# Expert stage: VectorE takes 19 of the last 64 second-table rows, sample rows move ahead of the last sixteen

## The diff under test

VectorE takes 19 rows of the last 64 (`DVE_SLOTS`): every third from the 12th of chunk 14 to the 15th of chunk 15, and every second of the last sixteen but the last two. It waits for each row's landing, multiplies it by the weight column and adds it to `v_sum` in SBUF; the sum is scaled by the gate and added to x apart from the PSUM result. ScalarE builds no diagonals for these rows, TensorE skips them, and their slots come free by a semaphore of their own, `v_added`. The 8 sample rows are gathered and mixed ahead of the last 16 expert rows, so the sample tile is finished before tile 3 (`NORM_TILES`). Variances and normalizations of tiles 0 to 2 stand between VectorE's rows. One semaphore (`cT_ps2`) is merged into another to make room for the new one. The diff without that merge and the new semaphore's declaration:

```diff
@@ -60,7 +60,7 @@
 LAST_FIRST = [TP, 0, 1, 2, 3]
-NORM_TILES = [[0, 1, 2, 3, TP], LAST_FIRST, [0, 1, 2, 3, TP], [0, TP, 1, 2, 3], [0, 1, 2, 3, TP]]
+NORM_TILES = [[0, 1, 2, 3, TP], LAST_FIRST, [0, 1, 2, TP, 3], [0, TP, 1, 2, 3], [0, 1, 2, TP, 3]]
 NORM_BANKS = [[4, 5, 6, 7], [4, 5, 6, 7], [6, 7], [4, 5, 6, 7]]
@@ -74,6 +74,9 @@
+LATE = TP * NE - CH // 2
+DVE_SLOTS = ([CH * (CHUNKS - 2) + s for s in range(11, CH, 3)] + [CH * (CHUNKS - 1) + s for s in range(2, 15, 3)] +
+             [LATE + s for s in range(0, 13, 2)])
 SAMPLE_PARTS = {8: 0, 10: 1, 12: 2, 13: 3}
@@ -224,6 +227,7 @@
         qT = cut(2 * PH, NTOK)
+        v_sum = arena[:, 2 * D:3 * D]
         v_ring = cut(RING, D)
@@ -304,6 +308,22 @@
             return SLOTS * layer + n
+
+        def v_place(n):
+
+            return n if n < LATE else n + NS
+
+        def mixed_before(layer, place):
+
+            return (SLOTS - len(DVE_SLOTS)) * layer + place - sum(v_place(d) < place for d in DVE_SLOTS)
+
+        def diagonals_before(layer, n):
+
+            return (TP * NE - len(DVE_SLOTS)) * layer + n - sum(d < n for d in DVE_SLOTS)
+
+        def added(layer, n):
+
+            return len(DVE_SLOTS) * layer + DVE_SLOTS.index(n) + 1
@@ -648,7 +668,7 @@
                 if n < TP:
-                    pe.wait_ge(hT_done, 2 * TILES * 2 + 2 * t + 2)
+                    pe.wait_ge(hT_done, 2 * TILES * 2 + 2 * NORM_TILES[2].index(t) + 2)
                 if n >= 2:
@@ -1307,12 +1327,20 @@
+                def v_free(place):
+                    for n in DVE_SLOTS:
+                        if v_place(n) == place:
+                            pool.wait_ge(v_added, added(layer, n))
+                            return
+                    pool.wait_ge(v_used, mixed_before(layer, place + 1))
+
                 def v_gather(n):
+                    place = v_place(n)
                     if n < RING:
 ...
                     else:
-                        pool.wait_ge(v_used, used_before(layer, n - RING + 1))
-                    gather(v_ring, n % RING, vt, eidx[:, n // NE, n % NE:n % NE + 1], v_ld)
+                        v_free(place - RING)
+                    gather(v_ring, place % RING, vt, eidx[:, n // NE, n % NE:n % NE + 1], v_ld)
@@ -1327,13 +1355,15 @@
                     v_gather(CH * (CHUNKS - LAG) + b)
-                for n in range(CH * (CHUNKS - LAG) + NS, TP * NE):
+                for n in range(CH * (CHUNKS - LAG) + NS, LATE):
                     v_gather(n)
+                for b in range(NS):
+                    v_free(LATE + b - RING)
+                    gather(v_ring, b, vt, eidx_s[:, b:b + 1], v_ld)
                 for i in range(TP - 1):
                     root(2 * layer + 2, i)
-                for b in range(NS):
-                    pool.wait_ge(v_used, used_before(layer, TP * NE + b - RING + 1))
-                    gather(v_ring, b, vt, eidx_s[:, b:b + 1], v_ld)
+                for n in range(LATE, TP * NE):
+                    v_gather(n)
                 for i in range(TP - 1, TILES):
@@ -1510,10 +1540,12 @@
                     n = TP * NE * layer + CH * m + s
+                    if CH * m + s in DVE_SLOTS:
+                        return
                     if s == 0:
 ...
                     if CH * m + s >= DIAGS:
-                        act.wait_ge(v_used, used_before(layer, CH * m + s - DIAGS + 1))
+                        act.wait_ge(v_used, mixed_before(layer, v_place(CH * m + s - DIAGS) + 1))
                     act.activation(diag[:, n % DIAGS], ident[:, :], ACT.Copy, scale=wgt[:, m % 4, s:s + 1]).then_inc(diag_done, 1)
@@ -1545,8 +1577,8 @@
                                 exponentials(p)
-                        if j == CHUNKS + 1 and s in (16, 18, 20):
-                            squares(k, (s - 16) // 2)
+                        if j == CHUNKS + 1 and s in (6, 9, 12):
+                            squares(k, (s - 6) // 3)
                     if j % PARTS == PARTS - 1 and j + 1 < CHUNKS:
@@ -1835,14 +1867,25 @@
+                def sample_mix():
+                    pe.wait_ge(wgt_done, (CHUNKS + 1) * (layer + 1))
+                    for b in range(NS):
+                        pe.wait_ge(v_ld[b], landed(layer, LATE + b))
+                        for half in range(2):
+                            mm = pe.matmul(ps[0:NS, 4 + half, :], wgt_s[:, b * NS:(b + 1) * NS],
+                                           v_ring[:, b, half * BW:(half + 1) * BW], start=(b == 0), stop=(b == NS - 1))
+                        mm.then_inc(v_used, 1)
+
                 def mix(m, s):
                     n = CH * m + s
+                    if n in DVE_SLOTS:
+                        return
                     t, bank = n // NE, 2 * (n // NE % 2)
 ...
                         pe.wait_ge(mix_free, TILES * layer + t - 1)
-                    pe.wait_ge(v_ld[n % RING], landed(layer, n))
-                    pe.wait_ge(diag_done, TP * NE * layer + n + 1)
+                    pe.wait_ge(v_ld[n % RING], landed(layer, v_place(n)))
+                    pe.wait_ge(diag_done, diagonals_before(layer, n + 1))
                     for half in range(2):
@@ -1852,6 +1895,8 @@
                     for s in range(CH):
+                        if CH * (j - LAG) + s == LATE:
+                            sample_mix()
                         mix(j - LAG, s)
@@ -1863,14 +1908,6 @@
                             pe.transpose(ps[:, 4, NS:2 * NS], gate[0:NS, TP], ident[0:NS, 0:NS]).then_inc(es_ps, 1)
-                pe.wait_ge(wgt_done, (CHUNKS + 1) * (layer + 1))
-                for b in range(NS):
-                    pe.wait_ge(v_ld[b], landed(layer, TP * NE + b))
-                    for half in range(2):
-                        mm = pe.matmul(ps[0:NS, 4 + half, :], wgt_s[:, b * NS:(b + 1) * NS],
-                                       v_ring[:, b, half * BW:(half + 1) * BW], start=(b == 0), stop=(b == NS - 1))
-                    mm.then_inc(v_used, 1)
-
             peer(0)
@@ -2196,7 +2233,7 @@
                     if j >= 4:
-                        dve.wait_ge(diag_done, TP * NE * layer + CH * (j - 3))
+                        dve.wait_ge(diag_done, diagonals_before(layer, CH * (j - 3)))
                     link.sync()
@@ -2221,7 +2258,7 @@
                             t = (j - LAG) // PARTS - 1
-                            dve.wait_ge(v_used, used_before(layer, NE * (t + 1)))
+                            dve.wait_ge(v_used, mixed_before(layer, NE * (t + 1)))
                             dve.wait_ge(gate_ld, 64 * (layer + 1))
@@ -2247,18 +2284,31 @@
                 weights_in(acts_s, acts_s2)
-                weights_out((CHUNKS + 1) * (layer + 1), acts_s, acts_s2, gate_s, wgt_s[:, ::NS + 1])
-                for i in range(TP - 1):
-                    variance(k, i)
-                for i in range(TP - 1):
-                    normalized(k, i)
-                dve.wait_ge(v_used, used_before(layer, TP * NE))
+                for i, n in enumerate(DVE_SLOTS):
+                    if n == CH * (CHUNKS - 1) + 11:
+                        weights_out((CHUNKS + 1) * (layer + 1), acts_s, acts_s2, gate_s, wgt_s[:, ::NS + 1])
+                    weight = wgt[:, n // CH % 4, n % CH:n % CH + 1]
+                    dve.wait_ge(v_ld[n % RING], landed(layer, v_place(n)))
+                    if i == 0:
+                        dve.tensor_scalar(v_sum, v_ring[:, n % RING], weight, None, ALU.mult).then_inc(v_added, 1)
+                    else:
+                        dve.scalar_tensor_tensor(v_sum, v_ring[:, n % RING], weight, v_sum, ALU.mult, ALU.add)\
+                           .then_inc(v_added, 1)
+                    if n == CH * (CHUNKS - 1) + 14:
+                        for i in range(TP - 1):
+                            variance(k, i)
+                    if n >= LATE + 2 and n <= LATE + 6:
+                        normalized(k, (n - LATE - 2) // 2)
+                    dve.wait_ge(v_added, added(layer, n))
+                link.link(dve.tensor_tensor(v_sum, v_sum, modp[:, 2], ALU.mult))
+                dve.wait_ge(v_used, mixed_before(layer, LATE + NS))
+                mixed(layer, TP)
+                variance(k, TP - 1)
+                link.link(dve.tensor_tensor(x[:, TP - 1], x[:, TP - 1], v_sum, ALU.add))
+                dve.wait_ge(v_used, mixed_before(layer, SLOTS))
                 mixed(layer, TP - 1)
-                variance(k, TP - 1)
-                dve.wait_ge(v_used, SLOTS * (layer + 1))
-                mixed(layer, TP)
+                normalized(k, TP - 1)
                 variance(k, TP)
-                normalized(k, TP - 1)
                 normalized(k, TP)
             peer(0)

```

More of the change, by code:

```diff
@@ L293, in build @@
         v_ld = [sem(f"v_ld{s}") for s in range(RING)]
-        u_used, v_used = sem("u_used"), sem("v_used")
+        u_used, v_used, v_added = sem("u_used"), sem("v_used"), sem("v_added")
         mix_free = sem("mix_free")
@@ L403, in build @@
```

(6 more changed lines are left out.)

## The program it belongs to

```python
def peer_block(xb, w_q, key1, key2, u_tab, v_tab):
    ...                                            # product-key top-16 of each head
    gate = jax.nn.softmax(top, axis=-1)
    u = jnp.take(u_tab, eidx, axis=0)              # first table
    act = jax.nn.gelu(jnp.einsum('thkd,td->thk', u, xb).astype(jnp.float32))
    w = (gate * act).astype(xb.dtype)
    v = jnp.take(v_tab, eidx, axis=0)              # second table
    return jnp.einsum('thk,thkd->td', w, v)

        # in each layer, after its mixer:
        x = x + g2[:, None, :] * peer(h, peer_w_q[i], peer_key1[i], peer_key2[i], peer_u[i], peer_v[i])
    return rmsnorm(x, final_g), ...
```

## Baseline

| | before |
|---|---|
| time, median of 3 runs | 4443.08 us (4434.67 to 4445.8) |
| profiled execution's own time | 4442.77 us |
| its span | 4441.2 us |
| TensorE busy | 3535.1 us (80%) |
| VectorE busy | 2413.1 us (54%) |
| GpSimd busy | 2079.1 us (47%) |
| ScalarE busy | 706.3 us (16%) |

### Its profile

How to read it: one execution, slowest core, us unless ns; L and a number is a source line. 1 busy time by engine, 2 the same in 40 slices (tenths; PEclk the granted TensorE clock), 3 DMA queues, 4 the chain that set the end, 5 groups by cost and what they waited for, 6 DMA issues and landing times.

```text
span 4441.2 us, 31492 instructions
## 1 busy us (share of the span) xinstructions
PE 3535.1 (80%) x9590; PEld 1431.3 (32%) x9590; DVE 2413.1 (54%) x5836; ACT 706.3 (16%) x1698; POOL 2079.1 (47%) x2201
## 2 busy tenths in 40 slices
PE   5698989999777777776877974798677777777778
PEld 1233333334422222222322343344222222222223
DVE  3233232323876677687763247128766676877641
ACT  1111011011011111111111232111111111111112
POOL 0110101000577776777775400005777767777754
PEclk7789999999999999999999987899999999999999
DMA  9731314121899999999999724218999999999997
GB/s 304 252 134 57 127 43 142 57 95 55 311 408 409 409 409 398 400 409 401 396 407 408 275 54 87 104 34 292 402 409 409 409 398 401 409 404 392 409 399 266
DMA packets 415380, 1285.97 MB, mean 290 GB/s; under 512 B 59790, under 2 KB 83502, under 8 KB 414255
## 3 DMA queue, kind: packets, MB, share of 16 engines
q0 software_dynamic: 309312, 1126.31, 65.0%
q1 hardware_dynamic: 97416, 155.13, 11.0%
q10 hardware_dynamic: 8500, 2.70, 0.3%
HBM read 1255.20 MB, written 28.79 MB: 289 GB/s over the span
## 4 chain that ended last, share of the span: by engine, by line
PE 36%; POOL 20%; DMA 20%; DVE 12%; issue 8%; ACT 2%; SPq 1%; ACTq 0%; POOLq 0%; DVEq 0%
POOL arena L1295 10%; DMA arena<-in_peer_v_dram,arena 10%; POOL w L1295 10%; PE ps L1847 9%; PE ps L1678 8%; DMA w<-in_peer_u_dram,arena 7%; PE ps L1777 3%; DVE arena L2215 3%; PE ps L1827 3%; PE ps L767 2%; DVE w L2215 2%; DMA w<-in_w_ada_dram 2%; PE ps L1697 1%; PE ps L1706 1%; PE ps L659 1%
## 5 line engine op out<-in xcount | busy, mean ns | idle before, releaser
L1847 PE MATMUL ps<-arena 128*128 128x512 f32 x4096 | 2001.1, 620 | 621.3 <-DMA arena<-in_peer_v_dram,arena 533.1
L2215 DVE CUSTOM_DVE_ANT_0 w<-w,ps 128x1024 f32<-128x1024 f32 x896 | 1090.0, 1218 | 698.7 <-DMA w<-in_peer_u_dram,arena 697.0
L1847 PEld LDWEIGHTS ps<-arena 128*128 128x128 f32 x4096 | 722.6, 192 | 1875.1 <-DMA arena<-in_peer_v_dram,arena 1172.0
L1295 POOL DMA_INDIRECT arena<-in_peer_v_dram,arena x1040 | 989.0, 951 | 470.7 <-PE ps L1847 241.6
L1295 POOL DMA_INDIRECT w<-in_peer_u_dram,arena x912 | 860.4, 943 | 281.1 <-issue 245.4
L1517 ACT ACTIVATE arena<-ident,arena 128x128 f32<-128x128 f32 x1024 | 393.8, 398 | 1600.0 <-PE ps L1847 1575.3
L1678 PE MATMUL ps<-w,hT 128*128 128x512 f32 x768 | 346.0, 605 | 0.0
L1827 PE MATMUL ps<-hT,w 128*128 128x512 f32 x512 | 277.9, 635 | 1.4 <-ACT arena L1482 1.4
L1257 POOL DMA_DIRECT2D out_dram<-arena x32 | 23.3, 728 | 519.8 <-DVE arena L1984 375.7
L1295 POOL DMA_INDIRECT arena<-in_peer_u_dram,arena x128 | 124.7, 974 | 233.8 <-DVE arena L2147 133.3
L1678 PEld LDWEIGHTS ps<-w,hT 128*128 128x128 f32 x768 | 144.0, 192 | 203.9 <-issue 200.4
(11 more groups left out here) (302 smaller groups left out, 2916.3 us busy)
## 6 DMA issues: line engine op xcount, KB each, us to landing
w<-in_w_ada_dram SPq DMA_DIRECT2D x48, 1024.0 KB, 7.5
w<-in_ret_w_in_dram SPq DMA_DIRECT2D x24, 1024.0 KB, 7.2
out_dram<-arena POOLq DMA_DIRECT2D x36, 512.0 KB, 3.3
arena<-in_peer_v_dram,arena POOLq DMA_INDIRECT x1040, 10.8
arena<-in_state_ret_dram POOLq DMA_DIRECT2D x32, 512.0 KB, 5.0
w<-in_peer_w_q_dram SPq DMA_DIRECT2D x16, 1024.0 KB, 7.2
w<-in_peer_u_dram,arena POOLq DMA_INDIRECT x912, 11.2
w<-in_ret_w_out_dram SPq DMA_DIRECT2D x8, 1024.0 KB, 6.0
```

Of the source, the lines that this page charges most:

```text
L1295: pool.indirect_dma_start(ring[:, slot, :], None, table, bass.IndirectOffsetOnAxis(ap=index, axis=0)).then_inc(landed_sem[slot], 16)
L1847: mm = pe.matmul(ps[:, bank + half, :], diag[:, n % DIAGS], v_ring[:, n % RING, half * BW:(half + 1) * BW], start=(n % NE == 0), stop=(n % ...
L2215: dve.tensor_tensor_reduce(row, row, h_ps, 1.0, 0.0, ALU.mult, ALU.add, acts[:, j % 2, s:s + 1]).then_inc(u_used, 1)
```

## Forecast, written ahead of the run

With 19 rows off TensorE, the gathers' landing at 1.28 us was to bound each tail: 22 less 5 us in layer 0, 27 less 3 in layer 1, so 4443 - 17 - 24 = 4402 us, range 4389 to 4417.

## On the chip

New time over old: 0.9922, so faster.

| | before | after |
|---|---|---|
| time, median | 4444.44 us (4434.67 to 4446.84, 4 runs) | 4409.03 us (4402.91 to 4411.01, 4 runs) |
| ratio, 95% interval | | 0.9922 (0.9904 to 0.9940) |
| span of the profiled execution | 4441.2 us | 4409.4 us |

What follows compares the result with a forecast made beforehand.

Steps and rivals of the forecast that it cites:

- The main cause: Each expert stage's tail: TensorE is the limit at 1.72 us a row; relieved of 19 rows, it lets gathers become the limit.
- TensorE's 33 us a layer: Each layer's tail: 19 rows at 1.72 us each come off TensorE, 33 us.
- the gathers' floor: Layer 1 after the last stall: 66 rows land at 1.28 us, plus 1.7 us: 86 us in place of 113.7.
- 22 were forecast: Layer 0's tail: 22 us off, against 27 in layer 1, since other loads share the transfers.
- 5 us for other loads: Layer 0's tail: other loads share the transfers, so 22 us off was taken in place of layer 1's 27.
- what VectorE costs behind its last row: End of each tail: VectorE's remaining work, layer 0's normalization and a 512 KB last store cost 5 us (layer 0), 3 (layer 1).
- The way to end slower: GpSimd's in-order issues, held two operations (2.6 us) by each of 38 rows: 99 us back against 66, 4476 us; slower: chance 0.03.

## Review

### Why the prediction was right, and where two of its terms were off

**The main cause, forecast and shown.** In the tail of each expert stage (from the end of TensorE's last long wait for gathers, the stall, to its last matmul) TensorE was the limit: it ran without a pause for 99.8 us of expert rows and 13.9 us of sample rows in layer 1, and 19 rows taken off it let the gathers run at their own pace. With the rows moved and the sample rows left at the end the ratio to the kernel before was 0.9941; with the sample rows moved ahead and no row on VectorE it was 1.0007. Together they give 0.9922, 35 us. With ten rows moved the ratio was 0.9935, with 26 it was 0.9927: ten rows bring 29 of the 35 us, and past 19 a further row brings nothing, because TensorE no longer sets the end. The order is worth something only beside the moved rows: in the profiles each layer's tail is then 6 us shorter with it, which the times, with overlapping intervals, do not confirm. This is what the prediction argued when it let TensorE's 33 us a layer count only down to the gathers' floor. Its time (4402 us) lies 7 us under the measured 4409, and the range (4389 to 4417) holds it.

**Mis-sized: how low the gathers' floor lies** (the least time that they take once TensorE is out of the way). The prediction took 66 gathers at the transfers' 1.28 us and one more row, 86 us from the stall's end to TensorE's end in layer 1. The trace of the changed kernel has 94.4 us. Less one row of 1.7 us that is 92.7 us, or 1.40 us a gather. In the first 9.1 us GpSimd still waited for slots that TensorE gave back and issued only three gathers; a little later the transfers are down to 250 GB/s (length, busy time PE PEld DVE ACT POOL, clock, DMA share, GB/s):

```profile
4312.80:4317.80 5.00, 5.00 (x13) 2.21 (x12) 1.50 (x2) 0.69 (x2) 3.99 (x4) 1.00 0.79 250
```

Between 4311.88 and 4361.18 us GpSimd issued 38 gathers, one each 1.33 us, nearly all without waiting for a slot. The last 16 came one each 1.49 us: GpSimd computes three roots among them (1.61 us), and the sample rows give slots back only at TensorE's 1.72 us. There three finished tiles are stored too, 1.57 MB, which is 3.8 us of transfers at 409 GB/s that the sum left out (queue: packets, MB, share of 16 engines; then the stores, 4303 to 4397 us):

```profile
q1 hardware_dynamic: 432, 1.57, 4.1%
...
out_dram<-h SPq DMA_DIRECT2D x3, 512.0 KB
```

The step that failed is the one that named the transfers alone, at their full pace from the stall on, as the floor: GpSimd's issue is a floor of nearly the same height, 0.94 us and 0.30 us between two. With nine gathers a layer cut to a sixteenth of their bytes, the tail stayed at 94.2 us. With VectorE's sum held in PSUM, which shortens the issues by 61 ns on the mean, it stayed at 94.7 us while the transfers ran at 409 GB/s from 4320 to 4340 us. Neither floor alone is the whole of it.

In layer 0 the tail fell by 16 us, from 114.5 to 98.4, where 22 were forecast. The prediction had taken off 5 us for other loads. In the tail's first 32 us (2425 to 2457) the gathers (q0) share the transfers with the weights of the next stage (q1):

```profile
q0 software_dynamic: 2388, 8.72, 69.2%
q1 hardware_dynamic: 2089, 4.16, 34.2%
...
w<-in_ssm_w_in_dram SPq DMA_DIRECT2D x4, 1024.0 KB, 22.0
```

At 409 GB/s 4.16 MB are 10.2 us, twice what was allowed; by this estimate, which no run tests, it is most of the difference.

**Mis-sized the other way: what VectorE costs behind its last row.** The prediction set 5 us in layer 0 and 3 us in layer 1 against the gain, for VectorE's chain and the larger last store. In layer 1 VectorE took up tile 3's sum 0.8 us after TensorE's last matmul (4397.15, 4397.96 us), and the stretch from that matmul to the end was 12.3 us, against 12.4 before: no cost at all. In layer 0, where VectorE was busy for 17.28 of 20 us among its last rows, it came 1.1 us after TensorE (2523.44, 2524.52), and the next stage's products began 7.5 us after TensorE's last row in place of 5.5: 2 us. So 2 us were lost where 8 had been set aside, while the floor was some 8 us too low in layer 1 and 6 us in layer 0. The two errors cancel in part, and to that extent it is luck that the forecast lies so near. By layers the profiled executions gained 14.2 us in layer 0 (from the stall's end to the next stage's first products, 120.0 to 105.8), where 17 were forecast, and 19.4 in layer 1 (from the stall's end to the end, 126.0 to 106.6), where 24 were.

**The way to end slower** that the prediction named was that VectorE's waits, each holding a ring slot, stop GpSimd's issues for two operations a row. That would have grown with the rows. In layer 1's tail GpSimd stood idle for 23.9 us ahead of its gathers, and the profile puts 10.9 us of it down to TensorE, 13.0 to the issues themselves and none to VectorE. With 26 rows the kernel was not slower than with 19 (0.9927 and 0.9922, intervals overlapping), so the waits were harmless; the issue was held up in another way, told below, and by far less.

**Open.** Which of the two floors gives way first if both are lowered, and how much of the 1.40 us lies in the slots that TensorE holds behind the stall and at the sample rows, or in the stores, no run separates.

### What to carry to other kernels

When an engine that limits a stretch is relieved, work out the floor of what comes next before moving more: here ten rows brought 29 of the 35 us that nineteen did, and twenty-six brought no more. Count into that floor whatever else moves in the stretch: here 4.16 MB of the next stage's weights in one layer and 1.57 MB of stores in the other. A gather has two floors, its transfer (1.28 us for 512 KB here) and its issue on GpSimd (0.94 us and 0.30 us between two); look in the waits for which one the issuing engine stands at, and expect nothing from lowering one of two equal floors. A reordering that shortens no engine's work, like the sample rows moved ahead by themselves, brings nothing as long as that engine sets the end; with the rows moved, the same order shortened each layer's tail by 6 us in the profiles.

### What the runs showed of the hardware

An operation of VectorE with both inputs in SBUF holds up a gather's issue on GpSimd that begins inside it. Kernel after, timeline (start us, length us):

```profile
4339.98 0.94 POOL L1315 DMA_INDIRECT arena<-in_peer_v_dram,arena  x1 [0.31 <-issue]
...
4341.11 1.28 DVE L2295 SCALAR_TENSOR_TENSOR arena<-arena 128x1024 f32<-128x1024 f32 x1 [5.97 <-DMA arena<-in_peer_v_dram,arena]
...
4341.22 1.98 POOL L1315 DMA_INDIRECT arena<-in_peer_v_dram,arena  x1 [0.30 <-issue]
...
4344.76 0.94 POOL L1315 DMA_INDIRECT arena<-in_peer_v_dram,arena  x1 [0.30 <-issue]
4344.79 1.28 DVE L2295 SCALAR_TENSOR_TENSOR arena<-arena 128x1024 f32<-128x1024 f32 x1 [2.39 <-DMA arena<-in_peer_v_dram,arena]
```

The issue that began 0.11 us into the operation ended 0.81 us after its end (4342.39, 4343.20) and took 1.98 us; the one that began 0.03 us ahead of the next operation took its usual 0.94. In layer 1's tail fourteen issues began inside such an operation with more than 0.15 us of it to go, and each ended 0.81 to 0.83 us after the operation. With the running sum in PSUM, so that the operation has one input in SBUF:

```profile
4331.20 1.29 DVE L2296 SCALAR_TENSOR_TENSOR ps<-arena,ps 128x1024 f32<-128x1024 f32 x1 [5.10 <-DMA arena<-in_peer_v_dram,arena]
...
4331.73 0.93 POOL L1316 DMA_INDIRECT arena<-in_peer_v_dram,arena  x1 [0.78 <-PE ps L1891]
```

The issue begins in the middle of the operation and takes 0.93 us; in the same run a normalization with both inputs in SBUF still held an issue up, to 1.67 us. The mean issue in layer 1's tail was 947 ns before, 1024 with 19 rows on VectorE, 963 with the sum in PSUM. The Trainium skill, SBUF — State Buffer, section Who interferes with whom, states the rule: a VectorE instruction with two SBUF inputs contends with a GpSimd instruction that reads SBUF, and one with at most one SBUF input, outside the two-port modes, does not. Both halves agree with these traces, 1.98 us and 0.93 us; that it is the reading of the indices from SBUF that is held up in the gather, no run here separates.
